# Thirty warm-up matmuls instead of sixteen, and the pool output's two splits moved ahead of the sample exponential and of both first head maxima

## The chip, the cores and the metric

The kernel runs on the eight NeuronCores of one Trainium2 chip, the same program on each with its own slice of the work. The time is the device time of the slowest core in microseconds (us). Five engines of a core appear below: TensorE (PE in the rows; its weight loads are PEld), VectorE (DVE), ScalarE (ACT), GpSimd (POOL) and SyncE (SP), which issues the large transfers. TensorE's granted clock is 1.00 at 2.4 GHz and 0.50 at 1.2 GHz.

## The reference

One inference step of one encoder layer, for a prompt of 512 rows and a sample of 64 rows behind 1024 cached rows. What matters here is the mixer:

```
h = rmsnorm(x);  z = h @ w_in            # columns: pool u | q | k | v | forget logits
o_pool = pool_mixer(u)                   # window means minus the token, per-group map, per-channel scale
s = q k^T * scale + (c_q - c_k), causal;  p = softmax(s);  o_fox = p v     # 8 heads x 64
x = x + concat(o_pool, o_fox) @ w_o
mk, mv = rmsnorm(mem) @ w_mk, rmsnorm(mem) @ w_mv      # memory keys and values
x = x + memory_attention(rmsnorm(x) @ w_mq, mk, mv) @ w_mo
up = rmsnorm(x) @ w_up;  x = x + (silu(conv(a)) * b) @ w_down
y = rmsnorm(x)
```

The softmax runs over the prompt's own keys for the prompt rows (eight heads, one at a time) and over cached and new keys for the sample rows (all heads together, in one tile of 116 rows).

## The kernel before, in words

Each core owns 64 prompt rows and 8 sample rows, and computes what it needs of the rest itself; the cores exchange nothing. The weights of all layers are one stream of 134 units of 512 KB, in an order fixed by the list ORDER. SyncE issues a unit as soon as its slot is free (8 slots at first, 15 and then 19 later on): line 528 waits until the unit that had the slot before is used. Most products are taken in three float32r passes: ScalarE rounds a unit to its upper part (w_hi, the copy of line 1163), VectorE subtracts to get the rest (w_lo, line 1468), and TensorE multiplies hi by hi, hi by lo and lo by hi.

Each engine runs a list written out by hand, and semaphores order the lists. Three places of it matter.

The start: TensorE first runs WARM matmuls on a cleared tile (line 669; 40 columns of weights, 320 moving columns), which wait for nothing but a clearing by GpSimd. Their results are not used; the last one raises a semaphore that ScalarE looks at much later, before it writes into that tile. Then come the value products: for each of eight blocks of x, five matmuls of 512 columns with x_hi (line 683) and five with x_lo (line 686), and after every second block ten with w_lo (line 700). The first of them needs the first block of x and half a unit of weights, landed and rounded.

The middle, where the sample's and the first heads' softmax meet. TensorE runs the sample scores, the pool products (lines 648 to 650, into bank 4), the scores of heads 0 and 1 (lines 839 to 847), memory key unit 3 (line 630), nine transposes of the sample's probabilities (line 878, after the sample exponential), the transposes of head 0's probabilities (line 858; they overwrite bank 4, so they wait for the low part of the pool output), then the scores of head 2, which overwrite head 0's bank, and of head 3, which overwrite head 1's (each waits for the exponential of the head that held the bank: sc_exp). Memory key unit 4 follows. ScalarE has in that place the sample exponential (line 1292), the four upper parts of the pool output out_hi (through line 1163), and the exponentials of heads 0 and 1 (line 1275). VectorE has the sample maximum (line 1596), the reciprocal of the sample's sum (line 1598, which waits for the sample exponential), the maximum of head 0 (line 1602), the four low parts of the pool output out_lo (through line 1471, after out_hi), and the maximum of head 1. The reciprocal's result is first used when s reaches 4 in ScalarE's head loop.

The end: the feed-forward part streams 66 units while TensorE multiplies.

Of the kernel before, what the change touches and what calls it, by code (L numbers as in the profile page):

```python
# [34 lines left out]
M = MP_ + MS_  # L35
# [9 lines left out]
NS = (PAIRS - 1) * QUAD + 2 * MS_  # L45
GROUPS, DPOOL = 4, 512
# [15 lines left out]
LEAD, WIDE_LEAD = 4, 6  # L62
WIDE_HI = 8

WARM = 16

TURN_LEAD = [WIDE_HI] * (NC - 3) + [7, 6, 6]
GATE_LEAD = [3] + [5] * (NC - 4) + [4, 3, 2]
# [119 lines left out]
def build(nc):  # L188
# [25 lines left out]
    with ctx:  # L214
# [5 lines left out]
        def place(name, shape, dtype=F32):  # L220
            size = 4
            for s in shape[1:]:
                size *= s
            at[name] = here[0]
            here[0] += (size + 31) // 32 * 32
            assert here[0] <= slab_bytes, (name, here[0], slab_bytes)
            return nc.alloc_sbuf_tensor_at(name, shape, dtype, offset=slab_at + at[name])
# [9 lines left out]
        def const(name, rows=P):  # L237
            return cst[0:rows, CST[name]]
# [10 lines left out]
        stat = place("stat", [P, 24])  # L249
# [12 lines left out]
        out_hi = place("out_hi", [P, KT, M], F32R)  # L262
# [149 lines left out]
        ps = ctx.enter_context(nc.psum_tensor("ps", [P, 8, 512], F32))  # L412

        def sem(name):
            return ctx.enter_context(nc.semaphore(name))
# [22 lines left out]
        pool_done, pool_hi_ready, pool_lo_ready = sem("pool_done"), sem("pool_hi_ready"), sem("pool_lo_ready")  # L438
        mk_f32_ready, mk_hi_ready, mk_lo_ready = sem("mk_f32_ready"), sem("mk_hi_ready"), sem("mk_lo_ready")
        mv_hi_ready, mv_lo_ready, mv_own_ready = sem("mv_hi_ready"), sem("mv_lo_ready"), sem("mv_own_ready")  # L440
        ss_max, ss_exp, ss_inv = sem("ss_max"), sem("ss_exp"), sem("ss_inv")
# [25 lines left out]
        def used(name, i):  # L467

            return UNIT[name, i] + 1

        def ahead(name, i):

            n = UNIT[name, i]
            return n + 1 + (LEAD if n + WIDE_LEAD < HI_FROM + 2 else WIDE_LEAD)
# [138 lines left out]
        def _(pe):  # L613
# [53 lines left out]
            pe.wait_ge(cleared, 1)  # L667
            for i in range(WARM):
                ins = mm(ps[0:40, 7, 0:KT * 40], wf_split[:, 0, :], wf_split[:].rearrange("p k h -> p (k h)"), start=True, stop=True)
# [488 lines left out]
        def _(act):  # L1158
# [3 lines left out]
            def copy(out, x, scale=1.0):  # L1162
                return nc.scalar.activation(out, x, ACT.Copy, scale=scale)  # L1163

            def weights(upto):

                for n in range(at_unit[0], min(upto, NU)):
                    if n in DIRECT:
                        continue
                    act.wait_ge(weight_landed[raw_slot(n)], 16 * raw_turn(n))  # L1170
                    if hi_before(n) >= 0:
                        act.wait_ge(weight_used, hi_before(n) + 1)
                    if n == HI_FROM:

                        act.wait_ge(sc_exp, HEADS)
                        act.wait_ge(early_stored, 16 * 4)
                    if n == HI_MORE:
                        act.wait_ge(ms_done, 2)
                    cols = slice(512 if n == 0 else 0, 1024)
                    copy(w_hi[hi_slot(n)][:, cols], w_raw[raw_slot(n)][:, cols]).then_inc(weight_hi_ready, 1)  # L1180
                at_unit[0] = max(at_unit[0], min(upto, NU))
# [89 lines left out]
            def exp(h):  # L1271
                act.wait_ge(sc_max, h + 1)
                if h >= 3:
                    act.wait_ge(pt_done, h - 2)
                nc.scalar.activation(prob[:, h % 3, :], ps[0:MP_, h % 2, :], ACT.Exp, bias=stat[0:MP_, h:h + 1],
                                     accum_out=stat[0:MP_, 8 + h:9 + h]).then_inc(sc_exp, 1)

            def turned(h):
                act.wait_ge(pt_done, h + 1)
                if h >= 2:  # L1280
# [6 lines left out]
            keys_hi(2)  # L1287
            weights(ahead("ck", 3))

            act.wait_ge(logf_stored, 16)  # L1290
            act.wait_ge(ss_max, 1)
            nc.scalar.activation(prob_s[:], sample_view, ACT.Exp, bias=stat[0:NS, 16:17],
                                 accum_out=stat[0:NS, 17:18]).then_inc(ss_exp, 1)
            act.wait_ge(pool_done, 1)
            for g in range(GROUPS):
                ins = copy(out_hi[:, g, :], ps[:, 4, g * M:g * M + M], const("pool_scale")[:, g:g + 1])
            ins.then_inc(pool_hi_ready, 1)
            exp(0)
            exp(1)
            act.wait_ge(st_done, 1)  # L1300
# [162 lines left out]
        def _(dve):  # L1463
# [3 lines left out]
            def minus(out, x, hi):  # L1467
                return nc.vector.tensor_tensor(out, x, f32(hi), ALU.subtract)  # L1468

            def scaled_minus(out, x, scale, hi):  # L1470
                return nc.vector.scalar_tensor_tensor(out, x, scale, f32(hi), ALU.mult, ALU.subtract)  # L1471

            def weights(upto):

                for n in range(at_unit[0], min(upto, NU)):
                    if n not in DIRECT:
                        dve.wait_ge(weight_hi_ready, split_before(n + 1))
                        minus(w_lo[raw_slot(n)][:], w_raw[raw_slot(n)][:], w_hi[hi_slot(n)][:]).then_inc(weight_lo_ready, 1)
                at_unit[0] = max(at_unit[0], min(upto, NU))
# [10 lines left out]
            for k in range(2, KT):  # L1490
                dve.wait_ge(sq_ready, k + 1)
                ins = nc.vector.tensor_tensor(ssq[:, 0:T], ssq[:, 0:T], x_raw[:, k, :], ALU.add)
# [42 lines left out]
            for out, r in ((z_min, slice(0, HEADS)), (z, slice(32, 40))):  # L1535
                nc.vector.tensor_tensor(out[:, 0:TP], ps[r, 2, :], row[r, 0:TP], ALU.mult)
                ins = nc.vector.tensor_tensor(out[:, TP:T], ps[r, 3, 0:TS], row[r, TP:T], ALU.mult)
# [39 lines left out]
            def memory_key(jd):  # L1577
                dve.wait_ge(weight_used, used("mk", jd))
                if jd >= 2:
                    dve.wait_ge(mk_lo_ready, jd - 1)  # L1580
                nc.vector.tensor_tensor(mk_f32[:, jd % 2, :], ps[:, 2 + jd % 2, 0:MEM], row_mem[:], ALU.mult).then_inc(mk_f32_ready, 1)

            weights(ahead("mk", 0))
            for (out, x), (hi, _) in zip(q_parts(qp_lo), q_parts(qp_hi)):
                dve.wait_ge(q_hi_ready, 2)
                minus(out, x, hi).then_inc(q_lo_ready, 1)
# [7 lines left out]

            dve.wait_ge(weight_used, used("ck", 3))
            nc.vector.tensor_reduce(stat[0:NS, 16:17], sample_view, X, ALU.max, negate=True).then_inc(ss_max, 1)
            dve.wait_ge(ss_exp, 1)
            nc.vector.reciprocal(stat[0:NS, 18:19], stat[0:NS, 17:18]).then_inc(ss_inv, 1)

            def maximum(h):  # L1600
                dve.wait_ge(sc_done, h + 1)
                nc.vector.tensor_reduce(stat[0:MP_, h:h + 1], ps[0:MP_, h % 2, :], X, ALU.max, negate=True).then_inc(sc_max, 1)

            maximum(0)
            dve.wait_ge(pool_hi_ready, 1)
            for g in range(GROUPS):
                ins = scaled_minus(out_lo[:, g, :], ps[:, 4, g * M:g * M + M], const("pool_scale")[:, g:g + 1], out_hi[:, g, :])
            ins.then_inc(pool_lo_ready, 1)
            maximum(1)
            memory_key(3)  # L1610
            weights(ahead("mk", 3))
            for s in range(2, HEADS + 1):
# [64 lines left out]
            for half in range(2):  # L1677
                weights(used("mq", 4 * half + 3) + 4)
                dve.wait_ge(mq_hi_ready, half + 1)
                for (out, x), (hi, _) in zip(mq_parts(mqp_lo, half), mq_parts(mqp_hi, half)):  # L1680
                    ins = minus(out, x, hi)
                ins.then_inc(mq_lo_ready, 1)
# [6 lines left out]
            def memory_prob_lo(pair):  # L1689
                dve.wait_ge(mt_hi_ready, pair + 1)  # L1690
                for (out, x), (hi, _) in zip(mt_parts(mpt_lo, pair), mt_parts(mpt_hi, pair)):
                    ins = minus(out, x, hi)
                ins.then_inc(mt_lo_ready, 1)
# [243 lines left out]
```

## Time and profile before

| what | us |
|---|---|
| median of 3 runs | 317.37 (316.86 to 318.3) |
| the profiled execution, its own time | 318.88 |
| its span, core 6, the slowest | 317.3 |
| its fastest core, core 1 | 310.3 |

The profiled execution took 1.51 us more than the median of the runs, and 1.56 us of its own time lie outside the span of the slowest core. Times in rows count from the first instruction of the core shown, which is core 6 unless another is named. TensorE is busy for 93% of the span, VectorE for 69%, ScalarE for 60%. A matmul's recorded duration includes the drain of its pipe, so that the next one starts before it ends: the pace is read from starts.

### The profile page before, as it was taken

How to read it: one execution, taken by the hardware profiler on the slowest of the kernel's cores; microseconds unless marked ns; L12 is line 12 of the kernel's file. 1: busy time of each engine (PE TensorE's matmuls, PEld its weight loads, DVE VectorE, ACT ScalarE, POOL GpSimd, SP SyncE). 2: the span in 40 equal slices, each digit the busy share in tenths (PEclk: the TensorE clock that was granted, in tenths of full speed). 3: DMA queues.
4: the chain of work that ended last, by engine and by line, in shares of the span. 5: the costliest groups of instructions: out<-in, count | busy, mean ns of one | idle time of the engine just before them, and what ended most of it. 6: DMA issues, size and time to landing. Idle time of an engine off the chain costs nothing.

```text
span 317.3 us, 5526 instructions; the slowest of 8 cores (310.3 to 317.3 us)
## 1 busy us (share of the span) xinstructions
PE 295.4 (93%) x1708; PEld 209.2 (66%) x1708; DVE 217.4 (69%) x327; ACT 191.0 (60%) x300; POOL 38.1 (12%) x66
## 2 busy tenths in 40 slices
PE   5799999999999899999999989999999999988970
PEld 3577787998888688785656765655555555664530
DVE  0688197896845546409887359979978767677880
ACT  1787185645553556528785748698585547484342
POOL 3021000451581112100000000000000000000000
PEclk9599999999999799999999999999999999999997
DMA  6999812068579549349999997999999999999201
GB/s 125 315 328 300 276 68 66 21 183 246 171 235 302 180 177 285 121 168 313 308 343 338 343 279 288 301 307 329 341 330 332 309 306 311 333 337 348 103 0 39
DMA packets 22380, 77.78 MB, mean 245 GB/s; under 512 B 2861, under 2 KB 3005, under 8 KB 22224
## 3 DMA queue, kind: packets, MB, share of 16 engines
q1 hardware_dynamic: 21328, 75.07, 74.4%
q0 software_dynamic: 1024, 2.36, 2.2%
q8 instruction: 15, 0.25, 0.3%
q14 instruction: 13, 0.11, 0.1%
HBM read 75.46 MB, written 1.96 MB: 244 GB/s over the span
## 4 chain that ended last, share of the span: by engine, by line
PE 68%; DVE 9%; DMA 8%; ACT 5%; issue 5%; SPq 3%; DVEq 0%; ACTq 0%
PE ps L629 28%; PE ps L630 15%; DMA w_raw<-stream 8%; PE ps L623 5%; DVE w_lo L1468 4%; PE ps L683 4%; PE ps L686 3%; PE ps L700 3%; SPq L537 3%; ACT w_hi L1163 2%; PE ps L868 1%; DVE x_own_sb L1652 1%; PE ps L847 1%; PE ps L888 1%; PE ps L816 1%
## 5 line engine op out<-in xcount | busy, mean ns | idle before, releaser
L1468 DVE TENSOR_TENSOR w_lo<-w_raw,w_hi 128x1024 fp32r<-128x1024 f32 x106 | 128.0, 1240 | 39.2 <-ACT w_hi L1163 38.1
L1163 ACT ACTIVATE w_hi<-w_raw 128x1024 fp32r<-128x1024 f32 (+1 forms) x107 | 107.5, 1043 | 25.7 <-DMA w_raw<-stream 22.5
L629 PE MATMUL ps<-w_hi,xt_hi 128*76 128x512 f32 (+1 forms) x88 | 37.3, 428 | 0.0
L629 PE MATMUL ps<-w_hi,xt_lo 128*76 128x512 f32 (+1 forms) x88 | 32.8, 377 | 0.0
L629 PE MATMUL ps<-w_lo,xt_hi 128*76 128x512 f32 (+1 forms) x88 | 25.7, 378 | 0.4 <-DVE w_lo L1468 0.4
L623 PE MATMUL ps<-w_raw,xt 128*76 128x512 f32 (+1 forms) x48 | 20.7, 556 | 0.0
L629 PEld LDWEIGHTS ps<-w_hi,xt_hi 128*76 128x76 f32 x88 | 12.7, 145 | 8.0 <-issue 2.8
L629 PEld LDWEIGHTS ps<-w_hi,xt_lo 128*76 128x76 f32 x88 | 12.7, 145 | 8.0 <-issue 2.8
L630 PE MATMUL ps<-mem_hi,w_hi 128*128 128x256 f32 x64 | 17.6, 309 | 0.0
L629 PEld LDWEIGHTS ps<-w_lo,xt_hi 128*76 128x76 f32 x88 | 12.3, 144 | 7.4 <-issue 1.1
L630 PE MATMUL ps<-x_hi,w_hi 128*128 128x288 f32 x64 | 17.1, 296 | 0.0
L630 PE MATMUL ps<-x_lo,w_hi 128*128 128x288 f32 x64 | 17.0, 294 | 0.0
L630 PE MATMUL ps<-mem_lo,w_hi 128*128 128x256 f32 x64 | 16.8, 296 | 0.0
L683 PE MATMUL ps<-w_hi,x_hi 128*128 128x512 f32 (+1 forms) x40 | 12.6, 452 | 3.8 <-ACT w_hi L1163 3.8
L629 PE MATMUL ps<-w_hi,hid_hi 128*76 128x512 f32 x34 | 15.4, 453 | 0.0
L630 PEld LDWEIGHTS ps<-mem_hi,w_hi 128*128 128x128 f32 x64 | 13.1, 205 | 1.7 <-issue 1.7
L629 PE MATMUL ps<-w_hi,hid_lo 128*76 128x512 f32 x34 | 13.3, 392 | 0.0
L630 PEld LDWEIGHTS ps<-mem_lo,w_hi 128*128 128x128 f32 x64 | 13.2, 206 | 0.0
L1471 DVE SCALAR_TENSOR_TENSOR x_lo<-x_raw,g_mix_sb,x_hi 128x576 fp32r<-128x576 f32 x8 | 6.3, 813 | 10.0 <-ACT x_hi L1163 10.0
L629 PE MATMUL ps<-w_hi,mem_hi 128*128 128x512 f32 x32 | 13.1, 409 | 0.0
L629 PE MATMUL ps<-w_hi,mem_lo 128*128 128x512 f32 x32 | 12.6, 395 | 0.0
L610 POOL DMA_DIRECT2D conv_a<-a_tok x6 | 3.2, 528 | 78.4 <-ACT a_tok L1163 78.4
(303 smaller groups left out, 588.6 us busy)
## 6 DMA issues: line engine op xcount, KB each, us to landing
w_raw<-stream SPq DMA_DIRECT2D x133, 512.0 KB, 13.7
x_raw<-x_by_feature SPq DMA_DIRECT2D x8, 288.0 KB, 9.6
mem_raw<-mem_by_feature SPq DMA_DIRECT2D x1, 1024.0 KB, 18.2
cst<-constants SPq DMA_DIRECT2D x1, 970.0 KB, 14.6
conv_a<-a_tok POOLq DMA_DIRECT2D x5, 152.0 KB, 7.1
w_raw<-stream SPq DMA_DIRECT2D x2, 256.0 KB, 5.4
x_own_sb<-x_own POOLq DMA_DIRECT2D x1, 304.0 KB, 9.9
g_fin<-g_final POOLq DMA_DIRECT2D x1, 304.0 KB, 9.4
```

What stands on the lines that cost most here:

```text
L537: sp.dma_start(w_raw[raw_slot(n)][:], d_stream[n]).then_inc(weight_landed[raw_slot(n)], 16)
L610: pool.dma_start(o_a[:, f0 * P:(f0 + nf) * P], a_tok[:, c % 2, 0:nf * P]).then_inc(a_stored[c % 2], 16)
L623: ins = mm(out, x, w_raw[raw_slot(n)][0:r, cols], start=first, stop=last)
L629: return mm(out, x, w, start=start, stop=stop, skip_group_check=shared) if moves else (mm(out, w, x, start=start, stop=stop, skip_group_ch ...
L630: mm(out, w, x, start=start, stop=stop, skip_group_check=shared))
L683: mm(ps[0:span.stop - span.start, t, :], x_hi[:, k, span], w_hi[hi_slot(n)][:, HALVES[i]], start=k == 0, stop=False)
L686: mm(ps[0:span.stop - span.start, t, :], x_lo[:, k, span], w_hi[hi_slot(n)][:, HALVES[i]], start=False, stop=False)
L700: ins = mm(ps[0:span.stop - span.start, t, :], x_hi[:, k, span], w_lo[raw_slot(n)][:, HALVES[i]], start=False, stop=k == KT - 1)
L816: ins = mm(ps[quadrant(j, 2 * MS_), 5 + u // 2, u % 2 * 256:u % 2 * 256 + 256], qs[:, j, :], w_raw[raw_slot(UNIT["ck", u])][:, j * 256:j * ...
L1163: return nc.scalar.activation(out, x, ACT.Copy, scale=scale)
L1468: return nc.vector.tensor_tensor(out, x, f32(hi), ALU.subtract)
L1471: return nc.vector.scalar_tensor_tensor(out, x, scale, f32(hi), ALU.mult, ALU.subtract)
```

## The change

The warm-up loop runs 30 matmuls instead of 16. On ScalarE the four copies to out_hi, with their wait for the pool products, move ahead of the sample exponential and its two waits. On VectorE the four out_lo instructions move ahead of the maximum of head 0, the maxima of heads 0 and 1 follow each other, and the reciprocal of the sample's sum, with its wait for the sample exponential, comes after both.

```diff
-WARM = 16
+WARM = 30
...
+            act.wait_ge(pool_done, 1)
+            for g in range(GROUPS):
+                ins = copy(out_hi[:, g, :], ps[:, 4, g * M:g * M + M], const("pool_scale")[:, g:g + 1])
+            ins.then_inc(pool_hi_ready, 1)
             act.wait_ge(logf_stored, 16)
             act.wait_ge(ss_max, 1)
             nc.scalar.activation(prob_s[:], sample_view, ACT.Exp, bias=stat[0:NS, 16:17],
                                  accum_out=stat[0:NS, 17:18]).then_inc(ss_exp, 1)
-            act.wait_ge(pool_done, 1)
-            for g in range(GROUPS):
-                ins = copy(out_hi[:, g, :], ps[:, 4, g * M:g * M + M], const("pool_scale")[:, g:g + 1])
-            ins.then_inc(pool_hi_ready, 1)
             exp(0)
             exp(1)
...
             nc.vector.tensor_reduce(stat[0:NS, 16:17], sample_view, X, ALU.max, negate=True).then_inc(ss_max, 1)
-            dve.wait_ge(ss_exp, 1)
-            nc.vector.reciprocal(stat[0:NS, 18:19], stat[0:NS, 17:18]).then_inc(ss_inv, 1)
-
...
-            maximum(0)
             dve.wait_ge(pool_hi_ready, 1)
             for g in range(GROUPS):
                 ins = scaled_minus(out_lo[:, g, :], ps[:, 4, g * M:g * M + M], const("pool_scale")[:, g:g + 1], out_hi[:, g, :])
             ins.then_inc(pool_lo_ready, 1)
+            maximum(0)
             maximum(1)
+            dve.wait_ge(ss_exp, 1)
+            nc.vector.reciprocal(stat[0:NS, 18:19], stat[0:NS, 17:18]).then_inc(ss_inv, 1)
             memory_key(3)
```

## Rows read from the trace of the kernel before

**Rows 1.** The page's slices: granted clock and DMA, in tenths, 40 slices of 7.9 us.
```profile
PEclk9599999999999799999999999999999999999997
DMA  6999812068579549349999997999999999999201
```

**Rows 2.** Two cores: span and mean granted clock.
```profile
core 6: 317.3 us, clock 0.977
core 7: 314.1 us, clock 0.983
```

**Rows 3.** Timeline of TensorE at the start: start, us, line, operands, count [idle before].
```profile
1.64 4.23 PE L669 MATMUL ps<-wf_split 128*40 128x320 f32 x16 [1.64 <-POOL ssq L555]
9.64 2.47 PE L683 MATMUL ps<-w_hi,x_hi 128*128 128x512 f32 x5 [3.77 <-ACT w_hi L1163]
...
15.96 1.32 PE L686 MATMUL ps<-w_hi,x_lo 128*128 128x512 f32 x5
17.12 2.50 PE L700 MATMUL ps<-w_lo,x_hi 128*128 128x512 f32 x10
```

**Rows 4.** Windows: stretch, length, busy us by engine (count), then PEclk, DMA share, GB/s.
```profile
5.40:8.90 3.50, 0.46 (x3) 0.13 (x1) 0.00 (x0) 2.09 (x3) 0.00 (x0) 1.00 0.92 234
8.90:15.70 6.80, 6.06 (x14) 4.47 (x15) 5.54 (x6) 4.87 (x7) 0.00 (x0) 0.50 0.99 315
...
104.40:107.80 3.40, 2.23 (x18) 1.12 (x16) 1.32 (x4) 2.32 (x10) 0.07 (x1) 1.00 0.96 284
107.80:111.30 3.50, 3.50 (x18) 3.40 (x17) 1.82 (x2) 1.48 (x3) 0.83 (x2) 0.51 0.07 28
```

**Rows 5.** Timeline of TensorE on core 7 at the start.
```profile
10.13 2.47 PE L683 MATMUL ps<-w_hi,x_hi 128*128 128x512 f32 x5 [4.04 <-ACT w_hi L1163]
...
14.01 1.33 PE L683 MATMUL ps<-w_hi,x_hi 128*128 128x512 f32 x5
```

**Rows 6.** Windows of core 7, columns as in rows 4.
```profile
8.00:16.00 8.00, 5.87 (x19) 4.51 (x20) 5.66 (x7) 6.55 (x9) 0.00 (x0) 0.79 1.01 327
104.00:114.00 10.00, 8.83 (x101) 7.51 (x100) 4.15 (x8) 6.07 (x14) 1.79 (x4) 1.00 0.60 184
```

**Rows 7.** Timeline of VectorE at the start.
```profile
11.14 1.54 DVE L1471 SCALAR_TENSOR_TENSOR x_lo<-x_raw,g_mix_sb,x_hi 128x576 fp32r<-128x576 f32 x2
```

**Rows 8.** Timeline of TensorE in the middle.
```profile
99.15 0.28 PE L650 MATMUL ps<-d_hi,wp_lo 128*128 128x76 f32 x1
...
103.73 1.06 PE L878 MATMUL ps<-cst,prob_s 116*128 116x116 f32 x9
104.94 0.43 PE L858 MATMUL ps<-cst,prob 66*128 66x66 f32 x4
...
106.68 0.42 PE L839 MATMUL ps<-decay_p,picks 65*66 65x512 f32 x1 [1.03 <-ACT prob L1275]
```

**Rows 9.** Timeline of ScalarE in the middle.
```profile
101.66 1.17 ACT L1292 ACTIVATE prob_s<-ps,stat 116x1088 f32<-116x1088 f32 x1 [2.62 <-DVE stat L1596]
...
102.82 0.96 ACT L1163 ACTIVATE out_hi<-ps,cst 128x76 fp32r<-128x76 f32 x4
103.90 0.68 ACT L1275 ACTIVATE prob<-ps,stat 66x512 f32<-66x512 f32 x1
...
105.76 0.68 ACT L1275 ACTIVATE prob<-ps,stat 66x512 f32<-66x512 f32 x1 [1.08 <-DVE stat L1602]
```

**Rows 10.** Timeline of VectorE in the middle.
```profile
100.28 1.28 DVE L1596 TENSOR_REDUCE stat<-ps 116x1 f32<-116x1088 f32 x1
...
103.89 0.91 DVE L1471 SCALAR_TENSOR_TENSOR out_lo<-ps,cst,out_hi 128x76 fp32r<-128x76 f32 x4
104.71 0.68 DVE L1602 TENSOR_REDUCE stat<-ps 66x1 f32<-66x512 f32 x1
```

**Rows 11.** The chain that ended last: start, us, what.
```profile
107.97 4.53 PE ps L630 x24
...
114.37 2.89 PE ps L630 x24
```

## The prediction

> **What bounds the kernel now.** I read the slices first, to see where an engine or a queue is full. TensorE's granted clock stands at 9 tenths or more nearly throughout, and the two low digits are in the second slice (7.9 to 15.9 us, a 5) and the fourteenth (103 to 111 us, a 7); DMA is full from the 23rd slice to the 37th, some 119 us [rows 1]. So the last third goes at the pace of the weight stream, and what stands ahead of it counts only if it moves the stream. The change touches two places, and each lies at one of the low digits.
>
> The start comes next. Sixteen warm-ups take 4.23 us from 1.64, 0.264 us each, which is 320 columns at 1.2 GHz. TensorE then idles 3.77 us until the first rounded weights are there at 9.64 [rows 3]. The clock was granted in full across that idle stretch, and stood at 0.50 from 8.9 to 15.7, exactly when the value products ran [rows 4]. So on this core the warm-up raises the clock and the idle time loses it again. The three groups of five products from 9.64 to 15.96 take 6.32 us; the fourth takes 1.16 us (15.96 to 17.12), at the full clock [rows 3].
>
> The middle last. TensorE's waits there are one of 1.03 us ahead of head 3's scores, put down to ScalarE's exponential, and 0.15 us between the sample's transposes (103.73 + 1.06 = 104.79) and head 0's (104.94) [rows 8]. ScalarE idled 1.08 us ahead of that exponential for VectorE's maximum of head 1 [rows 9], which stood behind four out_lo instructions of 0.91 us in sum [rows 10], which stood behind the out_hi copies, which ended at 102.82 + 0.96 = 103.78, behind the sample exponential [rows 9]. After the stall the clock falls to half for 107.8 to 111.3 [rows 4], and memory key unit 4 takes 4.53 us where the next unit takes 2.89 [rows 11].
>
> **Does an early loss reach the end, past the full weight stream?** Core 7 tests it in this same execution. Its first product starts 0.49 us later than core 6's (10.13 against 9.64). Its first two groups take 3.88 us, where full clock would need 2 x 1.16 = 2.32: a loss of 1.56 [rows 5], against 2.84 on core 6 (below). Its clock does not fall in the middle (1.00 over 104 to 114) [rows 6], which spares it the 1.64 us worked out below. By these three it should end 0.49 - 1.28 - 1.64 = 2.4 us ahead of core 6; it ends 3.2 us ahead (314.1 against 317.3) [rows 2]. So early losses pass through in full. The stream allows it because its units are issued as TensorE frees slots, so it starts earlier when TensorE does.
>
> **The warm-up, step by step.** Fourteen more matmuls lie in the 3.77 us of idle time. If the clock rises about where it does now, near 5.4, when some 14 are done, the other 16 take 0.133 us each and end near 7.6. If it does not rise at all they end at 1.64 + 30 x 0.264 = 9.56, still before 9.64. So on the slowest core they delay nothing; on a core whose data come earlier they may hold the first product up by a microsecond or so, and such a core has that to spare (the fastest core's span is 7 us shorter). ScalarE looks at the warm-up's semaphore only behind all its work on x, so it does not wait. The idle time shrinks from 3.77 us to between 0.1 and 2.0. If the clock is then full at 9.64, three groups take 3 x 1.16 = 3.48 instead of 6.32: **2.84 us**. Bounds: 0, if the clock falls anyway; 2.84, if it holds. Can the inputs keep up? At full pace the second block's x_lo group would start at 9.64 + 3 x 1.16 = 13.12, and VectorE has made two x_lo by 11.14 + 1.54 = 12.68 [rows 7]. That is the tightest point I found, and it holds by 0.4 us or, as the first of the two is the one needed, by 1.2. I take 2.84.
>
> The Trainium skill, in "TensorE: Matmul & The Clock Gate", Part 1, says that the slow clock is the default which activity releases, and that the point of release differs from run to run against the start of the kernel. By that rule core 6's 2.84 us is a draw, not a constant, and the mean of cores 6 and 7, 2.2 us, would be the better term; the sum below would be 0.6 us less. The trace agrees that it differs: core 7's clock was low for less of its products.
>
> **The middle, step by step.** ScalarE: the pool products end at 99.15 + 0.28 = 99.43 [rows 8], and ScalarE idles 2.62 us up to 101.66, waiting for the sample maximum [rows 9]. Four copies of 0.24 us fit there (99.5 to 100.5), and the exponential keeps its start. Behind the new wait stand the sample exponential and all else of ScalarE, but the wait ends 2.1 us before the sample maximum does (100.28 + 1.28 = 101.56) [rows 10].
>
> VectorE: from 101.5 it runs out_lo (0.82 without the last one's drain) to 102.3, the maximum of head 0 (0.6) to 103.0 and that of head 1 to 103.65, then the reciprocal, whose exponential ended at 102.83. ScalarE: the exponential of head 0 starts near 103.1 instead of 103.90, that of head 1 near 103.8 instead of 105.76; done, with the read of the sum, by 104.6.
>
> TensorE: the nine transposes still start at 103.73, since the sample exponential has not moved. Head 0's transposes no longer wait (pool low part ready at 102.3, not 104.8), and head 3's scores come up near 105.3 with their bank free since 104.6. Removed: 1.03 + 0.15 = 1.18 us, and up to 0.25 more, as the pipe's drains overlap again: I take **1.3** (bounds 0.8, if half a microsecond of it moves to another wait, and 1.43). What is late next is VectorE's reciprocal, whose reader comes two memory key units later, and memory key 3's product, which now stands behind it and is ready only near 103.9 anyway: no cost.
>
> The clock: with the stall gone, TensorE has no idle stretch here that a row shows. On core 6 the half clock cost 4.53 - 2.89 = **1.64 us** [rows 11]. Bounds: 0, if the clock falls all the same, and 1.64.
>
> No DMA is moved, and no queue is passed: SyncE's waits are on units used, so its issues follow TensorE. From 107.8 to 111.3 the DMA engines are at 0.07 [rows 4]: what had been asked for has landed, so the units that TensorE comes to earlier are there.
>
> **The sum.** 2.84 + 1.3 + 1.64 = 5.8 us off the slowest core: 318.88 - 5.8 = 313.1 for the profiled execution. Core 7 loses 1.56 + 1.3 = 2.9 and stands at 311.2 of span against core 6's 311.5, so it does not take over by much. The median of the runs is 1.5 below the profiled time; the same sum from it gives 311.6. Part of that 1.5 is which core's clock was unluckiest, and the change evens that out, so I stay between the two: **312.4 us**.
>
> **The rivals.**
> (a) The clock falls again between warm-up and products on one of the late cores. For it: up to 2.0 us of idle time remain, and in the middle a shorter stall (1.03 us) was followed by half clock on core 6. Against it: on core 7 the same stall was not [rows 6]. What the Trainium skill says of the point of release (page and part as above) speaks for this rival too. One low stretch costs what it costs core 7, 1.56, two what they cost core 6, 2.84: 314.0 to 315.2. With every core falling again the warm-up does nothing.
> (b) The middle gains nothing, as the wait moves from ScalarE's exponential to something behind it (VectorE's low part of a weight, or the transposed copies), or the clock falls there still: 312.4 + 1.3 to 2.9, so 313.7 to 315.3. Against it: all maxima and copies end 0.5 us or more before TensorE asks.
> (c) The gain is given back in the weight stream, which is full for 119 us: 316 to 317.4, no change to be measured. Against it is core 7's lead, which lasts through the stream.
> (d) Slower: with the early losses gone the cores enter the full stream closer together, and each gets less of the memory. The price is 1.2 us for every 1% over 119 us; it cancels the 5.8 us from 4.8% and makes the kernel slower by 0.5% from 6.2%, 319 us. The stream is full on its own engines already (9s in rows 1), and I saw nothing that ties its pace to the other cores.
>
> **How the numbers follow.** A measurement of this kernel tells about 0.5%, 1.6 us, from no change: under 315.8 is faster, over 319.0 slower. Forecast (311 to 313.7): 0.66. (a) 0.17, (b) 0.08, (c) 0.06, (d) 0.03. The forecast and nearly all of (a) and (b) lie under 315.8: faster 0.91, same 0.06, slower 0.03. The range runs from 310.8 (311.6, less the 0.13 that the middle may give more, less the 0.5 by which the runs shown lie below their median, rounded down) to 315.6 (the ends of (a) and (b)), and leaves out (c) and (d), about one in ten.
>
> **What would show it.** Thirty warm-ups from 1.64 that speed up half-way, an idle time under 2 us, a first group of five that takes 1.2 us instead of 2.3, and a clock of 1.00 from 8.9 to 15.7. The out_hi copies ahead of the sample exponential, no TensorE wait over 0.2 us between the sample's transposes and head 3's scores, a clock of 1.00 there, and memory key unit 4 in 2.9 us. Unit by unit the stream starts some 6 us earlier and keeps its pace. I am wrong if the clock in the first products is low again on the slowest cores, if head 3's scores still wait, or if the last units land no earlier than before.

## The result: 1.5% faster, and where 5.1 of the predicted 5.8 us came from

The changed kernel ran at 313.79, 312.52 and 312.55 us; a fourth execution (328.74) was in a slower state, with two cores at a mean clock of 0.90, and is left out, as such executions are in all comparisons below. The kernel before, beside it, had a median of 317.84 (316.86 to 318.49). The ratio is **0.9853 [0.9815, 0.9892]**. The median of the three, 312.55, lies beside the 312.4 forecast, and the range of 310.8 to 315.6 held it. The profiled execution is the one of 313.79: 5.09 us under the 318.88 of the profiled execution before.

Of the page's slices, the granted clock and the DMA line (tenths, 40 slices) answer to [rows 1]:

```profile
PEclk9999999999999999999999999999999999998897
DMA  6999722356699496299999997999999999999001
```

Both low digits are gone, at the start and in the middle. A new one (8, 8) stands near the end. Spans and mean clocks of two cores [rows 2]:

```profile
core 2: 312.2 us, clock 0.987
...
core 6: 310.3 us, clock 0.988
```

Core 6, the slowest before at 317.3, is 7.0 us shorter. Core 2 is the slowest now, and so the kernel gained only 5.1.

**The start.** TensorE's timeline on core 6 (start, us, line, operands, count, idle before) answers to [rows 3]:

```profile
1.64 6.54 PE L669 MATMUL ps<-wf_split 128*40 128x320 f32 x30 [1.64 <-POOL ssq L555]
9.48 1.39 PE L683 MATMUL ps<-w_hi,x_hi 128*128 128x512 f32 x5 [1.30 <-ACT w_hi L1163]
...
13.04 1.34 PE L686 MATMUL ps<-w_hi,x_lo 128*128 128x512 f32 x5
```

The thirty warm-ups end near 8.2, the idle time is 1.30 instead of 3.77, and three groups of five start 3.56 us apart in sum (9.48 to 13.04) instead of 6.32. The windows of core 2 (stretch, length, busy us by engine with counts, then clock, DMA share, GB/s) answer to [rows 4]:

```profile
8.90:15.70 6.80, 6.52 (x28) 5.07 (x29) 5.47 (x7) 4.93 (x8) 0.00 (x0) 1.00 0.98 315
101.00:104.40 3.40, 3.40 (x31) 2.58 (x30) 0.50 (x2) 2.85 (x8) 0.90 (x2) 1.00 0.90 325
104.40:107.80 3.40, 3.40 (x59) 3.06 (x57) 2.57 (x4) 1.19 (x3) 0.35 (x2) 1.00 0.03 10
287.20:290.60 3.40, 3.40 (x9) 1.93 (x9) 3.40 (x4) 2.07 (x3) 0.00 (x0) 0.50 0.42 167
```

The clock holds 1.00 through the first products and through the middle, where TensorE is busy without a gap (3.40 of 3.40). The last line is the new low digit: half clock on this core alone, 287 us into the span.

**The middle, on core 2.** TensorE [rows 8]:

```profile
100.47 1.06 PE L878 MATMUL ps<-cst,prob_s 116*128 116x116 f32 x9
...
101.58 0.43 PE L839 MATMUL ps<-decay_p,picks 65*66 65x512 f32 x1
...
101.88 0.42 PE L839 MATMUL ps<-decay_p,picks 65*66 65x512 f32 x1
```

ScalarE [rows 9]:

```profile
96.26 0.97 ACT L1163 ACTIVATE out_hi<-ps,cst 128x76 fp32r<-128x76 f32 x4 [0.49 <-PE ps L650]
98.39 1.17 ACT L1296 ACTIVATE prob_s<-ps,stat 116x1088 f32<-116x1088 f32 x1 [1.16 <-DVE stat L1596]
...
99.80 0.68 ACT L1275 ACTIVATE prob<-ps,stat 66x512 f32<-66x512 f32 x1
...
100.67 0.68 ACT L1275 ACTIVATE prob<-ps,stat 66x512 f32<-66x512 f32 x1
```

VectorE [rows 10]:

```profile
97.01 1.28 DVE L1596 TENSOR_REDUCE stat<-ps 116x1 f32<-116x1088 f32 x1
98.21 0.90 DVE L1471 SCALAR_TENSOR_TENSOR out_lo<-ps,cst,out_hi 128x76 fp32r<-128x76 f32 x4
99.03 1.27 DVE L1599 TENSOR_REDUCE stat<-ps 66x1 f32<-66x512 f32 x2
```

The low parts follow the sample maximum without a wait, both head maxima follow them, and both exponentials start before TensorE asks. From the nine transposes to head 3's scores (the second L839 line) TensorE takes 1.41 us instead of 2.95 (103.73 to 106.68). Memory key unit 4 in the chain that ended last, and the chain's end:

```profile
103.17 3.04 PE ps L630 x24
...
287.03 3.56 PE ps L629 x8
...
304.09 1.28 ACT L1351
305.38 0.30 ACT rstat L1351
306.08 0.72 ACT y_sb L1163
```

Unit 4 takes 3.04 us instead of 4.53 [rows 11].

**The gain by stages.** I cut each core's span at four marks, all read from starts in the trace: S, the first product with x_hi; T, the first of the nine transposes; M, the first product of the memory output projection, beyond which the chain and the slices show mostly the weight stream; E, the end.

| stage | core 6: before, after | gain | mean of 8 cores: before, after | gain |
|---|---|---|---|---|
| start to S | 9.64, 9.48 | 0.16 | 9.14, 8.69 | 0.45 |
| S to T | 94.09, 91.29 | 2.80 | 93.26, 91.30 | 1.96 |
| T to M | 87.23, 84.23 | 3.00 | 86.67, 84.20 | 2.47 |
| M to E | 126.36, 125.29 | 1.07 | 125.18, 125.17 | 0.01 |

Before, T to M was 87.15 to 87.28 on the five cores whose clock fell in the middle and 85.74 to 85.78 on the three whose clock did not. After, it is 84.2 on all eight. So the stall was worth 85.76 - 84.20 = 1.56, and the half clock behind it 87.22 - 85.76 = 1.46 in the mean of the five cores (1.39 to 1.52). From the slowest core to the slowest core (6 before, 2 after) the stages give 0.46 + 2.80 + 3.04 - 1.22 = 5.08.

Ahead of its late low stretch, core 2's TensorE had waited twice:

```profile
284.78 0.32 PE L1077 MATMUL ps<-cst,a_tok 76*128 76x76 f32 x2 [0.72 <-DVE hidden L1770]
...
287.03 1.00 PE L629 MATMUL ps<-w_lo,hid_hi 128*76 128x512 f32 x2 [0.88 <-DVE w_lo L1468]
```

The clock falls at 287.2, just behind the second wait. Core 1 of the same execution has the same two waits (0.73 and 0.88) and no fall.

### The profile page after: what moved, and what is told of

Same layout as the page of the kernel before. It is cut to its first block, busy times and chain, and to the rows that moved or that the text cites. A ratio compares the mean times of both kernels' runs of the same rounds, so it can differ in the third digit from the quotient of the medians.

```text
span 312.2 us, 5554 instructions; the slowest of 8 cores (307.3 to 312.2 us)
## 1 busy us (share of the span) xinstructions
PE 295.2 (95%) x1722; PEld 208.7 (67%) x1722; DVE 217.1 (70%) x327; ACT 191.6 (61%) x300; POOL 38.0 (12%) x66
## 3 DMA queue, kind: packets, MB, share of 16 engines
HBM read 75.46 MB, written 1.96 MB: 248 GB/s over the span
## 4 chain that ended last, share of the span: by engine, by line
PE 70%; DMA 8%; DVE 8%; ACT 4%; SPq 4%; issue 3%; DVEq 0%; ACTq 0%
PE ps L629 28%; PE ps L630 16%; DMA w_raw<-stream 7%; PE ps L623 5%; DVE w_lo L1468 4%; SPq L537 4%; PE ps L683 3%; PE ps L686 3%; PE ps L700 3%; DMA x_raw<-x_by_feature 2%; ACT w_hi L1163 2%; PE ps L868 1%; PE ps L847 1%; DVE x_own_sb L1651 1%; PE ps L858 1%
## 5 line engine op out<-in xcount | busy, mean ns | idle before, releaser
L630 PE MATMUL ps<-mem_hi,w_hi 128*128 128x256 f32 x64 | 16.2, 292 | 0.0
L630 PE MATMUL ps<-mem_lo,w_hi 128*128 128x256 f32 x64 | 15.5, 281 | 0.0
L629 PE MATMUL ps<-w_hi,hid_lo 128*76 128x512 f32 x34 | 13.8, 406 | 0.0
L630 PEld LDWEIGHTS ps<-mem_hi,w_hi 128*128 128x128 f32 x64 | 12.1, 188 | 1.7 <-issue 1.7
L629 PE MATMUL ps<-w_lo,hid_hi 128*76 128x512 f32 x34 | 11.4, 420 | 0.9 <-DVE w_lo L1468 0.9
L623 PEld LDWEIGHTS ps<-w_raw,xt 128*76 128x76 f32 x48 | 7.0, 146 | 7.8 <-issue 5.7
```

Source lines behind the costliest of these rows:

```text
L623: ins = mm(out, x, w_raw[raw_slot(n)][0:r, cols], start=first, stop=last)
L629: return mm(out, x, w, start=start, stop=stop, skip_group_check=shared) if moves else (mm(out, w, x, start=start, stop=stop, skip_group_ch ...
L630: mm(out, w, x, start=start, stop=stop, skip_group_check=shared))
```

## The experiments

My theory: three terms that add up. The warm-up keeps the clock up through the first products; the order takes a wait out of TensorE's list; the clock falls in the middle because of that wait, and stays up without it. The rivals: one part does all of it, or one of the order's two edits does; the clock falls in the middle for another reason (the small tiles there); the warm-up's effect is a draw of the run. The kernels ran on three chips, each beside the kernel before; its median on the chip stands in the third column, and the ratio is formed from all the executions, not from the two medians. "Before" and "changed" name the file that a diff starts from.

| kernel | executions, median us | kernel before, median us | ratio to before [95%] |
|---|---|---|---|
| thirty warm-ups alone | 5, 316.35 | 319.09 | 0.9917 [0.9889, 0.9945] |
| new order alone | 11, 315.56 | 319.09 | 0.9914 [0.9888, 0.9941] |
| thirty warm-ups, stall filled | 3, 315.58 | 319.09 | 0.9903 [0.9864, 0.9942] |
| thirty warm-ups, VectorE's order alone | 1, 318.07 | 319.09 | none |
| the same, once more | 9, 317.25 | 316.8 | 1.0000 [0.9975, 1.0024] |
| thirty warm-ups, ScalarE's order alone | 4, 314.07 | 316.8 | 0.9936 [0.9903, 0.997] |
| changed, 22 warm-ups | 1, 313.91 | 316.8 | none |
| changed, once more | 3, 314.47 | 318.70 | 0.9866 [0.982, 0.9913] |
| changed, 44 warm-ups | 5, 315.27 | 318.70 | 0.9879 [0.9844, 0.9914] |
| changed, first table load early | 6, 313.67 | 318.70 | 0.9845 [0.9807, 0.9884] |
| changed, both table loads early | 4, 312.0 | 318.70 | 0.9789 [0.9747, 0.9831] |

**Each part alone.** The kernel before with what stands above the dots, and the changed kernel with what stands below them:

```diff
-WARM = 16
+WARM = 30
...
-WARM = 30
+WARM = 16
```

> The kernel before with thirty warm-ups and nothing else. If the early loss passes in full, as predicted: the first products start at full clock on all cores, 2 to 2.8 us less, 315.2 from 317.8; the 1.03 us stall ahead of head 3's scores stays, and the clock falls behind it on some cores. Rival (the full weight stream evens losses out, and any one of the edits would bring the whole gain): 312.6, as with both. Rival (the warm-up does nothing for the end): 317.8.

> The changed order with sixteen warm-ups. If the stall and the half clock behind it are worth 1.3 + 1.6 us and add to the warm-up's part: 314.9 from 317.8, no wait of TensorE ahead of head 3's scores, first products at half clock as before. Rival (the stream evens losses out): 312.6. Rival (the order only matters by its stall, the half clock behind it is made up later): 316.5.

Each is worth 0.8 to 0.9%, and 0.83 + 0.86 = 1.69% stands against 1.34 and 1.47 of the two measurements of both: they add, within the intervals. With the warm-up alone, T to M stays at 85.7 to 85.8 on three cores and at 87.2 to 87.3 on the five whose clock fell in the middle. On two of its cores, 1 and 5, which had idled 2.85 and 1.94 us, the clock fell at the start all the same. With the order alone T to M is 84.2 on all eight, while S to T stays at 91.9 to 93.9. So neither part does the other's work. Core 3 of the warm-up alone, TensorE:

```profile
100.45 1.06 PE L878 MATMUL ps<-cst,prob_s 116*128 116x116 f32 x9
...
103.41 0.42 PE L839 MATMUL ps<-decay_p,picks 65*66 65x512 f32 x1 [1.03 <-ACT prob L1275]
```

and its windows:

```profile
103.00:104.00 1.00, 0.59 (x4) 0.39 (x6) 0.00 (x0) 1.00 (x6) 0.00 (x0) 0.99 0.79 291
104.00:107.40 3.40, 3.40 (x16) 2.49 (x13) 1.74 (x2) 1.55 (x4) 0.89 (x2) 0.50 0.16 66
```

The same wait, 1.03, and half clock right behind it, while TensorE is already busy again.

**Does the wait bring the clock down?** The warm-up alone, with the wait filled: eight matmuls whose results nobody uses, ahead of head 3's scores.

```diff
-WARM = 16
+WARM = 30
+FILL = 8
...
+                    if h == 3:
+                        pe.wait_ge(mk_f32_ready, 3)
+                        for i in range(FILL):
+                            mm(ps[:, 2, 0:MEM], ident_r[:], mem_hi[:, i, :], start=True, stop=True)
```

> Thirty warm-ups, the order of before, and eight matmuls of 256 columns with unused results in TensorE's stall ahead of head 3's scores, into a bank that is overwritten right after. The stall's length stays; if the fall of the clock is caused by the stall and costs 1.6 us of its own, no core's clock falls there and the time is 1.2 to 1.6 us under thirty warm-ups alone: 313.8 or so. Rival (the transposes, not the stall, bring the clock down, or the fall costs nothing at the end): the same as thirty warm-ups alone, 315.2.

TensorE on core 4, the slowest:

```profile
102.44 1.19 PE L840 MATMUL ps<-mem_hi,ident_r 128*128 128x256 f32 x8
103.64 0.42 PE L844 MATMUL ps<-decay_p,picks 65*66 65x512 f32 x1
```

and its windows:

```profile
101.00:103.60 2.60, 2.44 (x22) 1.95 (x20) 1.68 (x6) 1.52 (x5) 0.00 (x0) 1.00 1.03 310
103.60:107.00 3.40, 3.39 (x27) 2.66 (x27) 1.11 (x1) 2.19 (x6) 0.90 (x2) 1.00 0.29 116
```

Head 3's scores come no earlier against the transposes (2.95 us, as before), the tiles are the same, and the clock holds. T to M is 85.71 to 85.76 on all eight cores; unfilled it was 87.2 on five of eight. So it is the wait that brings the clock down, at 1.5 us a time, and the rival of the small tiles falls; the changed kernel, with the same tiles and no wait, holds the clock on all eight cores too. The time did not show it: the ratios differ by 0.4 us (0.9903 against 0.9917, with intervals of 0.3 to 0.4%), where 1.2 to 1.6 were expected. In the mean of the cores T to M is 0.96 us shorter than with the warm-up alone (85.73 against 86.69), but M to E took 0.94 longer in this execution (125.80 against 124.86).

**Is one of the order's two edits enough?** The warm-up and VectorE's list alone, or ScalarE's alone:

```diff
 # VectorE alone
-            dve.wait_ge(ss_exp, 1)
-            nc.vector.reciprocal(stat[0:NS, 18:19], stat[0:NS, 17:18]).then_inc(ss_inv, 1)
...
-            maximum(0)
             dve.wait_ge(pool_hi_ready, 1)
...
+            maximum(0)
             maximum(1)
+            dve.wait_ge(ss_exp, 1)
+            nc.vector.reciprocal(stat[0:NS, 18:19], stat[0:NS, 17:18]).then_inc(ss_inv, 1)
 # ScalarE alone: the four out_hi copies with their wait
 # ahead of the sample exponential, as in the change
```

> Thirty warm-ups and VectorE's new order alone; ScalarE's copies stay behind the sample exponential. Theory (the two moves work only together): VectorE now holds both maxima behind copies that end 1.2 us behind the sample exponential's start, so the exponentials of heads 0 and 1 come later and head 3's scores wait 0.3 to 1 us longer than with thirty warm-ups alone: 315.6 to 316. Rival (VectorE's row of maxima is what removes the stall): near 313.5.

> Thirty warm-ups and ScalarE's new order alone; VectorE keeps the reciprocal, the maximum of head 0, the four low parts and the maximum of head 1 in this order. Theory (the chain on VectorE is reciprocal behind the sample exponential, then 0.6 + 0.8 + 0.6 us of its own): the maximum of head 1 still ends some 2.4 us behind the sample exponential, the wait ahead of head 3's scores stays at 0.7 to 1.03 us, and the time is within 0.3 us of thirty warm-ups alone. Rival (the copies' place on ScalarE is what held the exponentials up): the wait goes, and the time is that of the changed kernel.

> Thirty warm-ups and VectorE's new order alone, once more, for a profile to be read. Theory (the two moves work only together): the four low parts now stand ahead of both maxima and still wait for copies behind the sample exponential, so both exponentials come later and TensorE waits 1.4 to 2 us there instead of 1.03 + 0.15: 0.3 to 1 us over thirty warm-ups alone. Rival (VectorE's order alone removes the stall): under 0.3 us of wait.

The first run of VectorE's order left one execution, 318.07 against 319.09, which settles nothing; the repeat gives 1.0000, where the warm-up alone had 0.9917. Three timelines of core 2 of the repeat, VectorE, ScalarE and TensorE:

```profile
102.83 0.91 DVE L1471 SCALAR_TENSOR_TENSOR out_lo<-ps,cst,out_hi 128x76 fp32r<-128x76 f32 x4 [2.32 <-ACT out_hi L1163]
```

```profile
101.77 0.96 ACT L1163 ACTIVATE out_hi<-ps,cst 128x76 fp32r<-128x76 f32 x4
...
104.43 0.68 ACT L1275 ACTIVATE prob<-ps,stat 66x512 f32<-66x512 f32 x1 [1.70 <-DVE stat L1599]
```

```profile
105.46 0.43 PE L858 MATMUL ps<-cst,prob 66*128 66x66 f32 x4 [1.73 <-ACT prob L1275]
```

VectorE is held for 2.32 us by an upper part that still stands behind the sample exponential, and with it head 0's maximum, its exponential, and TensorE for 1.73 us. T to M is 86.3 on the four cores without a fall (0.58 more than with the old order), 87.8 to 87.9 on three with one low stretch and 89.1 on one with two. The marks account for only part of the loss: in the mean of the cores T to M is 0.55 us longer than with the warm-up alone (87.24 against 86.69), while the ratios differ by 2.6 us. The two ran on different chips, and what the other 2 us are is not shown. ScalarE's order alone was no different from the warm-up alone (0.9936), and its core 0 still waits 0.87 us ahead of head 3's scores, since the low parts there still stand between the two maxima; T to M is 85.55 to 85.60 on the five cores that held the full clock, 0.17 less in the mean than with the old order. So one edit gives next to nothing or costs 0.58 us, and both together give 1.56.

**How long must the warm-up be?** Changed with 22 and with 44, and the changed kernel once more beside the latter:

> The changed kernel with 22 warm-ups. Theory (the idle stretch between warm-ups and products is what loses the clock): the warm-ups end near 6.5 us, 1.6 to 3.5 us of idle time remain, and the clock falls on some cores, those with the longest idle stretch first; the time lies between the changed kernel and the order alone, 1 to 2.5 us over the changed one. Rival (any count that gets the clock up once is enough): as the changed kernel.

> The changed kernel again, on the same chip as the three beside it: 0.985 of the kernel before, as in its first timing. If the parts add, this is the sum of thirty warm-ups alone (0.992) and the order alone (0.991), 0.983; if they overlap, it is nearer to either.

> The changed kernel with 44 warm-ups. Theory (what counts is when the first product starts and at which clock): the warm-ups end between 8.9 and 10.6 us, so no core idles ahead of its products and no clock falls there, but most cores' first product waits for the warm-ups: about 1 us later on the slowest core, 313.6 where the changed kernel takes 312.6. Rival (more warm-ups are safer and cost nothing): 312 or less.

With 22 there is one execution (313.91 against 316.8), too few for a verdict on the time, but its profile has both cases side by side. TensorE on core 7 and then its windows:

```profile
1.64 5.63 PE L669 MATMUL ps<-wf_split 128*40 128x320 f32 x22 [1.64 <-POOL ssq L555]
10.01 2.45 PE L683 MATMUL ps<-w_hi,x_hi 128*128 128x512 f32 x5 [2.74 <-ACT w_hi L1163]
```

```profile
10.00:13.40 3.40, 3.39 (x8) 2.62 (x9) 2.89 (x5) 2.67 (x4) 0.00 (x0) 0.51 0.94 280
```

The clock fell here and on three more cores, which had idled 2.46 to 2.74 us; it held on the four that had idled 0.42 to 2.18. With thirty the same can happen: core 7 of the changed kernel's second profile, its slowest,

```profile
10.34 1.44 PE L683 MATMUL ps<-w_hi,x_hi 128*128 128x512 f32 x5 [2.76 <-ACT w_hi L1163]
11.57 2.33 PE L686 MATMUL ps<-w_hi,x_lo 128*128 128x512 f32 x5
```

and its windows:

```profile
10.30:11.50 1.20, 1.17 (x5) 0.97 (x6) 0.99 (x2) 1.20 (x3) 0.00 (x0) 1.00 1.01 336
11.50:15.00 3.50, 3.50 (x10) 2.58 (x10) 3.50 (x5) 2.44 (x4) 0.00 (x0) 0.51 1.03 316
```

S to T is 92.82 there instead of 91.3, and that execution took 315.46. Over the seven profiled executions with thirty warm-ups (changed twice, the two runs on table loads below, and the warm-up alone, filled, and with VectorE's order), the clock of 4 cores of 56 fell early, in 3 of the seven. They had idled 1.94, 2.41, 2.76 and 2.85 us; cores that held had idled up to 2.0. With 44 no core fell, but the warm-ups ended after the data were there: S at 10.04 in the mean of the cores against 9.01. The time was no better (0.9879 against 0.9866).

Sixteen can fail in a second way. On core 3 of the kernel before, and on cores 5 and 7 of the order alone, the clock did not come up before 13.8 to 14.0 us, in the midst of the products (S to T 93.2 to 93.6). With thirty it was up by 7.6 us on every core of the seven executions.

**What limits the start and the end next?** ScalarE at the start of the changed kernel, core 2:

```profile
6.33 1.28 ACT L1163 ACT_TABLE_LOAD   x1 [6.33 <-DMA x_raw<-x_by_feature]
7.63 0.78 ACT L1163 ACTIVATE x_hi<-x_raw,g_mix_sb 128x576 fp32r<-128x576 f32 x1
```

The load of the function table waits with the first rounding for x, and at the chain's end above a second one (304.09, 1.28 us, ahead of the root at L1351) stands in the last steps of the kernel. Both can go earlier, behind a small activation that needs no late data. The first kernel has the lines above the dots, the second also the new line below them:

```diff
+            act.wait_ge(cleared, 1)
+            copy(col[:, 15:16], one[:])
...
+            nc.scalar.activation(rstat[0:M, 15:16], eps[0:M], ACT.Sqrt)
             root(3, 0)
```

> The changed kernel, with one small ScalarE copy into an unused column ahead of the wait for the first data, so that ScalarE's first table load (1.28 us, now between the landing of the first block of x and its rounding) is over before the data land. Theory (a delay or a lead of the first product passes to the end in full): the first product starts 0.7 to 1.28 us earlier on the late cores, where the warm-ups' end allows it, and the time is 0.7 to 1.2 us under the changed kernel. Rival (from here on the weight stream sets the end): no change.

> As the kernel with the early table load, and a square root of one column on ScalarE behind its last weight, so that the table load of the last root (1.28 us between the last squares and the last root in the chain that ended last) is over before the squares. Theory: another 1.28 us off the end of every core, 2.0 to 2.5 us under the changed kernel. Rival: something else ends last there, the residual's other half or the output's scale, and less than half of it shows.

The first alone brings S to 8.37 in the mean of the cores (9.01 without), and 0.8 us in the median, inside the intervals. T to M is 0.27 us shorter as well (83.93 against 84.20), which no row here explains. Both together give 0.9789 against 0.9866 for the changed kernel on the same chip, 312.0 against 314.47: the fastest version here. The two intervals just touch (0.9831 and 0.982); the executions lie apart (311.71 to 313.51 against 314.35 to 315.46). ScalarE at the start of core 3, with both:

```profile
1.57 1.28 ACT L1163 ACT_TABLE_LOAD   x1 [1.57 <-POOL ssq L555]
2.87 0.20 ACT L1163 ACTIVATE col<-one 128x1 f32<-128x1 f32 x1
6.75 0.78 ACT L1163 ACTIVATE x_hi<-x_raw,g_mix_sb 128x576 fp32r<-128x576 f32 x1 [3.68 <-DMA x_raw<-x_by_feature]
```

and the chain's later part:

```profile
287.84 2.03 PE ps L629 x8
...
303.33 0.30 ACT rstat L1353
304.04 0.72 ACT y_sb L1163
```

From the last matmul's start to the end it takes 8.89 to 8.98 us on the eight cores instead of 10.17 to 10.26, so the second load was worth its own 1.28. The Trainium skill, in "ScalarE: Activation LUTs", What ACT_TABLE_LOAD costs, has about 1.28 us for the load, which the row matches, and a drain of about 1.38 us beside it; the 1.28 us that came off here are the load alone and show no such drain, and the measurement decides.

## Why the prediction held, and which of its steps did not

- **An early loss reaches the end.** Right: on the mean of the cores 4.88 us were gained by M and 4.88 at E. The stream gave nothing back, which rules out rivals (c) and (d) in this execution. In others M to E differs by up to 1.8 us in the mean of the cores (124.25 with 22 warm-ups, 126.09 with 44), though their M differs by 0.25 only: a gain of a microsecond can drown in that. And single cores do not keep their distance. The four cores that were at M by 183.9 took 123.7 to 124.3 us from there, the four that came from 184.6 on took 125.3 to 127.6; why is not shown. The prediction's test by core 7 had the same in it: its lead over core 6 was 2.27 at M and 3.26 at the end, so the 3.2 was not the early loss alone.
- **The warm-up, 2.84.** Core 6 gave 2.80, at the upper bound. But it was the unluckiest core: the mean over eight is 1.96, as before S to T ran from 92.65 to 94.09. The prediction's sentence on the Trainium skill's rule ("TensorE: Matmul & The Clock Gate", Part 1: the point of release differs from run to run) took 0.6 off the sum, which makes 5.2. The spread of S to T agrees with that rule. That the profiled executions differ by 5.09 does not speak for the 5.2: from slowest core to slowest core S to T gave 2.80 in full, and what was missing was lost behind M.
- **The order, 1.3.** Mis-sized: 1.56, above the bound of 1.43. Each step fell where it was put: measured from the transposes, as the prediction's times were, the copies, the two exponentials and the low parts start within 0.15 us of them. What was missed is between TensorE's own matmuls. From the sample's transposes to head 0's it is 0.90 us instead of 1.21, where the wait was 0.15, and from there to head 3's scores 0.51 instead of 1.74, where the wait was 1.03: 0.36 more than the waits, for which the prediction took 0.12 and allowed 0.25. That overlapping drains do it is only argued.
- **The half clock in the middle, 1.64.** The mechanism is right and was shown by filling the wait; the size is 1.46 to 1.51 in the mean of the cores that fell. The prediction read it from one memory key unit, 4.53 - 2.89; unit 4 takes 3.04 even at full clock.
- **The sum, 5.8.** Right for core 6 up to M: 0.16 + 2.80 + 3.00 = 5.96. The step that failed is "core 7 ... does not take over by much": it compared two cores only. Core 2 took over, with 127.58 us from M to E where core 6 had 126.36. That 1.22 has a place: eight products at 287 us take 3.56 us there at half clock, and 2.03 on the slowest core of the fastest version, whose clock held. Core 2 had no such stretch before. Without it core 2 would have ended near 310.7 (312.24 - 1.53, an estimate), and core 4, at 311.1, would have been the slowest. Five other profiles have such a late fall, on one core each, and in all six it comes within 0.9 us of the end of a wait of TensorE of 0.87 to 2.46 us. So it looks like the middle over again; but most cores had such waits without a fall, and no run filled them, so the cause of the late falls is argued and not shown.
- **The median, 312.4.** That 312.55 came so close is partly luck: the order gave 0.26 more than its term and the start 0.46 that no term had, core 2's longer way from M to E took 1.22, and the place between the two sums was chosen by judgement.
- **Rival (a)** did not happen in the first profile, but it is no rare case: 3 of 7 executions, and one of them, the changed kernel's own, took 315.46. The 0.17 looks too low. A chance taken from idle times of one execution missed how far the first product moves with the data: 7.52 to 10.75 us over the cores of the seven profiles.
- **Rival (b)** did not happen: no wait took the place of the one removed.

## What to carry to other kernels

Each fall of the clock here had a wait of TensorE ahead of it: look for such a wait, price the wait and the half clock behind it separately, and test it by filling the wait with unused matmuls. With several cores, price a change on the mean of the cores and ask which core is slowest next; the slowest core's own loss is an upper bound. Where two engines hand work to each other, move both sides: VectorE's alone made the middle 0.58 us longer here, ScalarE's alone 0.17 shorter, and both together 1.56 shorter.

## What the runs showed of the hardware that was not expected

- A wait of about a microsecond between busy stretches was followed by half clock on five of eight cores and not on the other three, in the kernel before and again with the warm-up alone; the price was 1.4 to 1.5 us each time.
- At the start, idle times of 1.94 to 2.85 us lost the clock and others up to 2.18 did not: no length parts the two.
- The same work from M to E took 123.7 to 127.6 us on the eight cores of one execution, a spread larger than what either part of the change was worth, and the cores that came to M later took longer.
